# A four-layer hybrid backbone: another division of the RMS norms between layers

**Trace summary.** How to read it: one execution, slowest core, us unless ns; L and a number is a source line. 1 busy time by engine, 2 the same in 40 slices (tenths; PEclk the granted TensorE clock), 3 DMA queues, 4 the chain that set the end, 5 groups by cost and what they waited for, 6 DMA issues and landing times.

```text
span 3044.5 us, 40444 instructions
## 1 busy us (share of the span) xinstructions
PE 2669.3 (88%) x16415; PEld 2218.3 (73%) x16415; DVE 1226.7 (40%) x1782; ACT 903.8 (30%) x1719; POOL 1366.7 (45%) x819
## 2 busy tenths in 40 slices
PE   7999988887788878696799899899899598999987
PEld 6976658877777777596784694695695398977667
DVE  3255552555655555513322412412422313165552
ACT  2144431433444444302221231221231201144431
POOL 2534445345654545450540641651651444545442
PEclk8999999988899888796899999999999798999998
DMA  7342203243444342231120220221221222221101
GB/s 239 101 127 73 77 24 98 72 134 105 139 118 119 103 114 61 85 96 38 43 78 28 71 83 23 84 70 37 70 74 47 89 67 84 70 72 21 29 17 60
DMA packets 293169, 238.94 MB, mean 78 GB/s; under 512 B 60878, under 2 KB 276496, under 8 KB 291972
## 3 DMA queue, kind: packets, MB, share of 16 engines
q1 hardware_dynamic: 285584, 200.38, 22.2%
q10 hardware_dynamic: 2404, 21.22, 1.7%
q0 software_dynamic: 5008, 14.81, 1.5%
HBM read 212.28 MB, written 24.09 MB: 78 GB/s over the span
## 4 chain that ended last, share of the span: by engine, by line
PE 70%; DVE 13%; ACT 6%; POOL 5%; issue 4%; POOLq 1%; DMA 1%; ACTq 0%; DVEq 0%; SPq 0%
PE ps L252 11%; PE ps L255 10%; PE ps L256 10%; PE ps L2362 4%; PE ps L1179 3%; PE ps L1243 3%; PE ps L2373 2%; PE ps L2306 2%; PE ps L1225 2%; PE ps L1574 2%; DVE room L1879 2%; POOL w_hi L271 2%; PE ps L2322 2%; PE ps L1577 2%; PE ps L1578 2%
## 5 line engine op out<-in xcount | busy, mean ns | idle before, releaser
L271 POOL TENSOR_TENSOR w_hi<-ring,ones 128x1024 fp32r<-128x1024 f32 (+1 forms) x190 | 382.9, 2015 | 627.4 <-DMA ring<-in_ssd_w_in_dram 166.2
L272 POOL TENSOR_TENSOR w_lo<-ring,w_hi 128x1024 fp32r<-128x1024 f32 (+1 forms) x190 | 476.7, 2509 | 14.9
L252 PE MATMUL ps<-h_hi,w_hi 128*128 128x320 f32 x992 | 319.4, 322 | 36.7 <-POOL w_lo L272 20.1
L252 PE MATMUL ps<-room_r,w_hi 128*128 128x320 f32 x960 | 304.0, 317 | 37.2 <-DVE room_r L739 28.4
L255 PE MATMUL ps<-h_lo,w_hi 128*128 128x320 f32 x992 | 315.2, 318 | 0.0
L256 PE MATMUL ps<-h_hi,w_lo 128*128 128x320 f32 x992 | 314.8, 317 | 0.0
L255 PE MATMUL ps<-room_r,w_hi 128*128 128x320 f32 x960 | 299.5, 312 | 0.0
L256 PE MATMUL ps<-room_r,w_lo 128*128 128x320 f32 x960 | 299.3, 312 | 0.0
L1388 POOL TENSOR_TENSOR room<-room 128x640 f32<-128x640 f32 (+1 forms) x148 | 164.8, 1151 | 243.5 <-DVE room L1328 243.5
L1574 PE MATMUL ps<-h_hi,w_hi 128*128 128x320 f32 x736 | 251.8, 342 | 2.7 <-POOL w_lo L272 2.7
L1577 PE MATMUL ps<-h_lo,w_hi 128*128 128x320 f32 x736 | 241.2, 328 | 0.0
(11 more groups left out here) (357 smaller groups left out, 5484.8 us busy)
## 6 DMA issues: line engine op xcount, KB each, us to landing
yT<-in_ada_w_dram SPq DMA_DIRECT2D x28, 1024.0 KB, 7.9
ring<-in_ssd_w_in_dram SPq DMA_DIRECT2D x48, 512.0 KB, 4.9
ring<-in_ml_w_in_dram SPq DMA_DIRECT2D x48, 512.0 KB, 4.6
room<-acs_rows SPq DMA_DIRECT2D x80, 256.0 KB, 5.2
ring<-in_mla_w_in_dram SPq DMA_DIRECT2D x24, 512.0 KB, 4.9
hT<-in_ada_w_dram SPq DMA_DIRECT2D x12, 1024.0 KB, 5.0
xT<-x_rows ACTq DMA_DIRECT2D x4, 2560.0 KB, 9.6
room<-in_ada_w_dram SPq DMA_DIRECT2D x8, 1024.0 KB, 12.5
```

Source lines behind the costliest of these rows:

```text
L252: mm = pe.matmul(wide(b)[:, c], hi, x_hi[:, c], start=start, stop=False)
L271: pool_t.after(pool.tensor_tensor(hi, raw, one.broadcast_to(raw.shape), ALU.mult))
L272: pool.tensor_tensor(lo, raw, hi.bitcast(F32), ALU.subtract).then_inc(w_split, 1)
```

**Starting point.**

- median of 3 runs: 3039.27 us (3038.72 to 3042.76)
- profiled execution: 3046.02 us, span 3044.5 us
- mean granted TensorE clock: 0.927
- TensorE busy: 2669.3 us (88%)
- VectorE busy: 1226.7 us (40%)
- ScalarE busy: 903.8 us (30%)
- GpSimd busy: 1366.7 us (45%)
- chain that ended last: PE 70%, DVE 13%, ACT 6%, POOL 5%, issue 4%

**Computes.**

```python
def rmsnorm(x, g):
    xf = x.astype(F32)
    y = xf * lax.rsqrt(jnp.mean(xf * xf, axis=-1, keepdims=True) + NORM_EPS)
    return (y * g.astype(F32)).astype(x.dtype)

def modulate(x, g, shift, scale):
    return rmsnorm(x, g) * (1 + scale) + shift

# per layer: h = modulate(x, norm_g[l], shift, scale); x = x + gate * (mixer(h) @ w_out)
```

**Modification.** In the norms behind the layers (not the first one) VectorE adds the squares of tiles 1 to 6 onto those of tile 0, one by one within the output projection, in a `norm_add` ahead of its wait for the next product. TensorE sums two tiles instead of eight, both behind the last product: the accumulated one and tile 7. For all five norms the five diagonal blocks are written by ScalarE, as copies of the identity with the inverse root as scale. In the norms behind the layers ScalarE runs a root of one element ahead of the first square. VectorE's loop over output tiles, which was a loop of the hardware, is unrolled.

```diff
--- before.py
+++ after.py
@@ -302,6 +302,7 @@
 
         ada_wide, ada_copied, ada_done, ada_read = sem("ada_wide"), sem("ada_copied"), sem("ada_done"), sem("ada_read")
         squared, summed, sums_read, rooted = sem("squared"), sem("summed"), sem("sums_read"), sem("rooted")
+        added = sem("added")
         scaled, h_ready = sem("scaled"), sem("h_ready")
 
         out_done, out_read = sem("out_done"), sem("out_read")
@@ -555,6 +556,8 @@
             for k in range(KD):
                 if l:
                     act.wait_ge(out_read, 2 + KD * (l - 1) + k + 1)
+                if l and k == 0:
+                    act.activation(ada_rows[0:1, 0:1], ones[0:1, 0:1], ACT.Sqrt)
                 act.activation(n_sq(l)[:, k], xT[:, k], ACT.Square).then_inc(squared, 1)
                 if l < layers and k in (X_FIRST - 1, KD - 1):
                     part, moved = (slice(0, X_FIRST), x_moved) if k < X_FIRST else (slice(X_FIRST, KD), x_moved_end)
@@ -562,8 +565,12 @@
                                   xT[:, part].rearrange("p a b -> p (a b)")).then_inc(moved, 16)
 
         def norm_act(act, l):
-            act.wait_ge(sums_read, 3 * l + 1)
+            act.wait_ge(sums_read, 2 * l + 1)
             act.activation(n_col, n_col, ACT.Sqrt).then_inc(rooted, 1)
+            act.wait_ge(sums_read, 2 * l + 2)
+            for tt in range(NT):
+                ins = act.activation(n_diag[:, tt * P:(tt + 1) * P], ident[:], ACT.Copy, scale=n_col[:, tt:tt + 1])
+            ins.then_inc(rooted, 1)
             if l < layers:
                 for k in range(KD):
                     act.wait_ge(scaled, KD * l + k + 1)
@@ -573,35 +580,47 @@
 
         def norm_sum(pe, l, k):
 
-            pe.wait_ge(squared, KD * l + k + 1)
+            if 0 < l and 0 < k < KD - 1:
+                return
+            if l and k == 0:
+                pe.wait_ge(added, (KD - 2) * l)
+            else:
+                pe.wait_ge(squared, KD * l + k + 1)
             for tt in range(NT):
                 mm = pe.matmul(n_sums[:, tt:tt + 1], n_sq(l)[:, k, tt * P:(tt + 1) * P], ones[:, 0:1],
                                start=(k == 0 and tt == 0), stop=(k == KD - 1 and tt == NT - 1))
             mm.then_inc(summed, 1)
 
+        def sums_done(l, more=0):
+
+            return KD + 3 * (l - 1) + 2 + 1 + more if l else KD + more
+
+        def norm_add(dve, l, k):
+
+            dve.wait_ge(squared, KD * l + k + 1)
+            if k > 1:
+                dve.wait_ge(added, (KD - 2) * (l - 1) + k - 1)
+            dve.tensor_tensor(n_sq(l)[:, 0], n_sq(l)[:, 0], n_sq(l)[:, k], ALU.add).then_inc(added, 1)
+
         def norm_spread(pe, l):
 
-            pe.wait_ge(sums_read, 3 * l + 3)
+            pe.wait_ge(rooted, 2 * l + 2)
             for tt in range(NT):
                 mm = pe.matmul(n_rstd[:, tt * P:(tt + 1) * P], ones[:], n_diag[:, tt * P:(tt + 1) * P], start=True, stop=True)
             mm.then_inc(summed, 1)
 
         def norm_roots(dve, l):
 
-            dve.wait_ge(summed, (KD + 1) * l + KD)
+            dve.wait_ge(summed, sums_done(l))
             dve.tensor_scalar(n_col, n_sums, 1.0 / D_MODEL, EPS, ALU.mult, ALU.add).then_inc(sums_read, 1)
 
         def norm_inverse(dve, l):
-            dve.wait_ge(rooted, l + 1)
+            dve.wait_ge(rooted, 2 * l + 1)
             dve.reciprocal(n_col, n_col).then_inc(sums_read, 1)
-            dve.wait_ge(sums_read, 3 * l + 2)
-            for tt in range(NT):
-                ins = dve.tensor_scalar(n_diag[:, tt * P:(tt + 1) * P], ident[:], n_col[:, tt:tt + 1], None, ALU.mult)
-            ins.then_inc(sums_read, 1)
 
         def norm_scale(dve, l, k):
             if k == 0:
-                dve.wait_ge(summed, (KD + 1) * (l + 1))
+                dve.wait_ge(summed, sums_done(l, 1))
                 dve.wait_ge(x_moved, 32 * l + 16)
             if k == X_FIRST:
                 dve.wait_ge(x_moved_end, 16 * l + 16)
@@ -728,8 +747,7 @@
                     mm.then_inc(out_done, 1)
                 else:
                     slab_through(pe, mm, last_cols(m % 2), out_done)
-                if m:
-                    norm_sum(pe, l + 1, m - 1)
+            norm_sum(pe, l + 1, 0)
             norm_sum(pe, l + 1, KD - 1)
 
         def out_dve(dve, l, kt, rstd=None, tmp=None, gains=None):
@@ -742,28 +760,20 @@
                                                    in1=y_hi[:, k].bitcast(F32), op0=ALU.mult, op1=ALU.subtract)
                 ins.then_inc(y_split, 1)
             dve.wait_ge(x_moved, 32 * l + 32)
-            n = SLAB // kt
-            tr, per = D_MODEL // n // 2, 2 * (n // P)
             if rstd is not None:
                 ssd_out_scale(dve)
-            with trips(dve, tr) as i:
+            for m in range(KD):
+                if m > 1:
+                    norm_add(dve, l + 1, m - 1)
+                dve.wait_ge(out_done, KD * l + m + 1)
+                src = wide(big(m % 2))
                 if rstd is not None:
-                    dve_t.enter(i, per)
-                for at in range(per):
-                    m = per * i + at
-                    dve.wait_ge(out_done, KD * l + m + 1)
-                    src = wide(big(at % 2))
-                    if rstd is not None:
-                        dve_t.after(dve.tensor_tensor(tmp[:, at % 2], src, rstd, ALU.mult))
-                        src = tmp[:, at % 2]
-                    for s in range(2):
-                        xm = xT[:, bass.ds(m, 1), seg(s)].rearrange("p a b -> p (a b)")
-                        g = mod[:, l, bass.ds(2 * KD + m, 1), s:s + 1].rearrange("p a b -> p (a b)")
-                        ins = dve.scalar_tensor_tensor(out=xm, in0=src[:, seg(s)], scalar=g, in1=xm,
-                                                       op0=ALU.mult, op1=ALU.add)
-                    ins.then_inc(out_read, 1)
-            if rstd is not None:
-                dve_t.leave(tr)
+                    dve_t.after(dve.tensor_tensor(tmp[:, m % 2], src, rstd, ALU.mult))
+                    src = tmp[:, m % 2]
+                for s in range(2):
+                    ins = dve.scalar_tensor_tensor(out=xT[:, m, seg(s)], in0=src[:, seg(s)], scalar=mod[:, l, 2 * KD + m, s:s + 1],
+                                                   in1=xT[:, m, seg(s)], op0=ALU.mult, op1=ALU.add)
+                ins.then_inc(out_read, 1)
 
 
         y_out = yT[:, 0:KD, :].rearrange("p a b -> p (a b)").rearrange("p (t d) -> p t d", d=D_MODEL)
```

**Forecast.** TensorE was taken to set the pace in the output projections, with everything serial between layers. Savings of 29 + 9.5 + 2.5 = 41 us gave 2998 us; with some given back the forecast was 3000 us, range 2989 to 3014.

**Outcome.** The edit saved 1.1% of the run time.

The changed kernel takes 3005.98 us (median of 4 executions, 3003.74 to 3011.41) against 3039.48 us (3038.72 to 3042.76) of the kernel before: 33.5 us less, a ratio of 0.989 with a 95% interval of 0.9873 to 0.9908. Timed a second time beside the kernel before it took 3002.92 us against 3043.58 us, a ratio of 0.9865 (0.9848 to 0.9882). The profiled executions took 3011.41 us (span 3009.9) after and 3046.02 us before.

A forecast was written before the change was run, and what follows sets the result against it.

The forecast's parts named there:

- The size of a sum: In the output projections each sum of squares costs TensorE 1.2 to 1.3 us; 24 removed, taken as 29 us.
- The serial part: Between layers everything is serial; shorter norms there save 9.5 us by the diagonal and 2.5 us by the table load.
- the diagonal: In two norms, ScalarE writing the five blocks in 1.6 us instead of VectorE's 6.71 and 6.17 gives 9 to 10 us.
- the table load: The root's table load, 1.28 us, leaves the chain in two norms: 2.5 us.
- The two norms that were counted as even: In the norms other than the two with slow diagonals, moving the diagonal to ScalarE neither gains nor loses.
- The slower ending: In the four projections the granted clock falls by an eighth, adding about 47 us, ending near 3046 us; no chance given.
- What was given back: At a layer's first products, waiting for GpSimd's splitting of weights returns some of the gain: forecast 3000 instead of 2998 us.

**Why the prediction was right, and where its terms missed.**

The forecast was 3000 us, within 2989 to 3014 us, and 3005.98 us was measured, 3002.92 us when it was timed again. The direction and the range held.

**The main cause is the 24 sums of squares that TensorE no longer makes between the products of the output projections.** TensorE is busy for all of each projection, so whatever is put between its products is paid in full: 328.9 us for the four projections before, 302.1 us after, 26.8 us less. With only this part of the change (the adds on VectorE, two sums per norm) the kernel took 3016.02 us against 3042.72 us, 26.7 us less, ratio 0.9909 (0.9893 to 0.9926). The adds cost nothing: 0.82 us each in layers 1 and 2, where VectorE still waited 10.9 us for each product, and 0.83 to 1.66 us in layers 0 and 3, where it still waited 3.7 us and more. Unrolling VectorE's loop alone left the projections at 328.7 us.

**The size of a sum was overestimated.** The forecast took 29 us, 1.2 to 1.3 us for each, from two waits of VectorE of 12.12 and 13.41 us. The first wait was short for a reason of VectorE's own: a reciprocal kept it busy until 1278.85 us, so it began the first drain 0.39 us behind TensorE's closing matmul and the second only 0.23 us behind it. Its drains were 14.24 us apart, but TensorE's closing matmuls (1278.69, 1293.09 and 1308.61 us) were 14.40 us apart without a sum between and 15.52 us with one. The difference is 1.12 us, and the steady period of the changed kernel is those 14.40 us. One pair of waits at the beginning of a pipelined loop is no measure of its steady state.

**The serial part was right up to the first scaled tile, but 4 to 6 us of it were lost right behind that.** The forecast gave 9.5 us to the diagonal and 2.5 us to the table load, 12 us; the time from the last drain to the first scaled tile fell by 13.4 us over the four norms, and with this part alone (the diagonal on ScalarE and the early root) the kernel took 3028.95 us against 3042.72 us, 13.8 us less. ScalarE writes the five blocks in 1.57 us where an estimate had 1.6 us. Behind layers 0 and 2, VectorE had taken 6.71 and 6.17 us; the cause, which the forecast named only as being beside GpSimd's work, is shown: with GpSimd's work there held back until the diagonal was written, VectorE took 1.07 us for the same five instructions. The two norms that were counted as even gave 0.7 us (behind layer 1) and 0.1 us beyond the table load (behind layer 3). The load itself, 1.28 us, went from the chain of two norms to ahead of their first squares. The first norm, which the forecast counted as even too, had its first scaled tile 0.3 and 2.8 us sooner (at 45.79 and 43.27 us in two traces of the changed kernel, 46.09 us before).

What the forecast left out is that the next layer can't start on the scaled tile alone: its first product also needs a low part of h, which VectorE makes beside GpSimd's work. The first products of layers 1, 2 and 3 came 18.14, 12.10 and 15.93 us behind the last drain before and 13.74, 11.42 and 13.23 us after. That is 7.8 us sooner, where the scaled tiles were 12.0 us sooner; with the last norm's 1.4 us the serial part is worth 9.2 us at the first products, and 7.7 us in the second trace. Behind layer 2 the loss doesn't show any more at the next layer's first drain: from last to first drain it was 404.7 us before and 400.1 us after. But that stretch also took 401.7 and 401.8 us in two traces whose norm there was as before, so it varies by 3 us by itself.

The Trainium skill, page SBUF — State Buffer, section on who interferes with whom, says that VectorE and GpSimd share one pair of ports that a VectorE operation in a two-port mode, or a GpSimd operation, holds for its whole length, and that ScalarE has ports of its own. The times in the traces agree: 1.07 us with GpSimd idle, 6.71 us beside it for the blocks on VectorE, and 1.57 us on ScalarE in all four norms behind the layers, whatever GpSimd did. The ports, and the mode in which VectorE ran, they don't show.

**The slower ending did not come.** It needed a granted clock that falls by an eighth in the projections once the pauses of the sums are gone. (Its price was too low: 380 us at seven eighths of the clock take a seventh longer, an estimated 54 us and not 47.) In the trace the granted clock is 1.00 in all four, before and after.

**What was given back is settled in part.** The forecast took 1 to 2 us off for first products that would wait for GpSimd's splits of weights. They waited for VectorE's low parts of h instead, which ran beside GpSimd's work: TensorE waited 5.61 and 6.91 us at the first product of layer 1 in the two traces of the changed kernel, 3.28 us before, because the first pair of low parts took 3.33 and 4.64 us in place of 1.01 us. That is 2.3 and 3.6 us of the norm's 6.7 us. With GpSimd held back until the diagonal was written, the first pair, beside a memset of GpSimd, took 1.0 us, and a later one, beside its splits of weights, 3.94 us.

The rest is open. The stretch of layer 1 from the first scaled tile to the first drain is 6.1 and 9.3 us longer than before, so that layer 1 as a whole lasts about as long as before (758.6 and 761.8 us from the last drain of layer 0 to its own first, against 759.2 us). In both traces TensorE waits 4.2 and 4.1 us there for loads of modulation weights, against 0.2 us before; with the low part that adds up to 6.3 and 7.5 us. With parts of the change alone the stretch from drain to drain was 756.3 us (sums) and 755.7 us (diagonal and early root), and those waits were at most 0.9 us. Whether the earlier start of the layer brings those waits about, or they come and go by themselves, was not tried. The two parts taken alone gave 26.7 and 13.8 us, 40.5 us together; the whole change measured 33.5 us less when it was timed first and 40.7 us less the second time, so the difference between the two timings is as large as what would have to be explained. That the forecast came within 6 us of the first and 3 us of the second is in part luck: the 24 sums were taken 2.2 us too high, the norms up to the scaled tile 1.4 us too low, and the 4 to 6 us that the low parts took back were not in it, only 1 to 2 us for another cause.

**What to carry to other kernels.**

Where one engine is busy for the whole of a stage, take small work from between its operations and give it to engines that wait for it, and price it by the steady period with and without it, not by the waits of the first iterations. In a serial chain between stages, compare each short operation with its median elsewhere: blocks that take 0.27 us alone and 6.7 us for five in one norm are being held up by a neighbour, and an engine that doesn't collide, or a neighbour that waits, gives it back. Follow such a gain as far as the first operation of the next stage: the hold-up can move on to the operation behind. An operation that loads a table can be run once ahead of time, in a pause of the engine that runs it.

**What the runs showed of the hardware.**

- Moving an operation earlier can lengthen it. With the sums gone and the diagonal left on VectorE, the norm behind layer 0 began earlier against GpSimd's work, and the same five blocks took 9.29 us in place of 6.71 us.
- The hold-up moves on to the next VectorE operation. With the diagonal on ScalarE, the pairs that make the low parts of h, 1.01 us each before, took 3.33 and 3.85 us behind layer 0 beside GpSimd's splits, and TensorE's first product of layer 1 waited 5.61 us for the first of them in place of 3.28 us. With GpSimd held back only until the diagonal was written, three later pairs took 2.69, 3.94 and 2.31 us.
- On ScalarE a root of one element ahead of the squares keeps its table through squares, a further root and five copies: no second load stands in the chain. The Trainium skill, page ScalarE: Activation LUTs, section on what a table load costs, gives about 1283 ns for the load and about 1380 ns for a drain with it. The load took 1.28 us here, as the page has it; behind layer 3 the time from the scaling of the sums to the reciprocal fell from 1.78 to 0.49 us, 1.29 us, so of the drain nothing was seen in this chain.
